# A decoder layer on eight cores: FFN pieces issued inside the last attention iterations, copies moved between engines, the last two FFN groups interleaved

### What does this kernel compute?

```python
h = x @ w_in                       # columns: gMLP u | gMLP v | q | k | v
a_out = gelu(u) * (tril(W_s) @ LN(gelu(v)) + b)      # in chunks of 128 tokens, 8 heads
b_out = sliding-window attention(rope(q), rope(k), v) # window 128, 8 q heads, 2 kv heads, sinks
mix = concat(a_out, b_out) @ w_out
x = LN1(ALPHA * x + mix)
ff = square(relu(x @ w_ff1)) @ w_ff2                  # 1024 -> 4096 -> 1024
x = LN2(ALPHA * x + ff)
```

### What was edited?

The copies of q, k and v out of PSUM go from ScalarE to VectorE. The score step D is cut into two halves by kv head; the exponentials of the first half are issued before the copy F_evac, those of the second half after it. The FFN operations are put in a list, and the first three of them (`ff1`, `ff1`, `ff2`) are issued in iterations 16 and 17 of the loop, together with the aliases and the load of the second weight slot that they need; the rest follows the loop. In the order of the FFN steps, the groups 6 and 7 alternate for each run of 512 tokens, where before group 6 was done for all tokens and then group 7.

```diff
@@ -420,10 +420,10 @@
                     last = e.matmul(ps[2][:, 0:256], l, Win[:, kc, 1536:1792], start=(kc == 0), stop=(kc == 7))
                 return last
             S.op("pe", WIN + [("XT", b)], [("ps", 0), ("ps", 1), ("ps", 2)], f)
-            S.op("act", [("ps", 2)], ["qk_k"], lambda e: e.copy(out=qk[:, 512:640], in_=ps[2][:, 0:128]))
-            S.op("act", [("ps", 2)], [("vext", vs)], lambda e: e.copy(
-                out=vext[:, vs, :, 0:64], in_=ps[2][:, 128:256].rearrange("p (h d) -> p h d", h=2)))
-            S.op("act", [("ps", 1)], ["qk_q"], lambda e: e.copy(out=qk[:, 0:512], in_=ps[1][:, :]))
+            S.op("dve", [("ps", 2)], ["qk_k"], lambda e: e.tensor_copy(qk[:, 512:640], ps[2][:, 0:128]))
+            S.op("dve", [("ps", 2)], [("vext", vs)], lambda e: e.tensor_copy(
+                vext[:, vs, :, 0:64], ps[2][:, 128:256].rearrange("p (h d) -> p h d", h=2)))
+            S.op("dve", [("ps", 1)], ["qk_q"], lambda e: e.tensor_copy(qk[:, 0:512], ps[1][:, :]))
             S.op("act", [("ps", 0)], ["vg"], lambda e: e.activation(
                 out=vg[:], in_=ps[0][:, :], func=AF.Gelu_apprx_tanh))
 
@@ -480,25 +480,25 @@
             S.op("act", [("ps", 7)], ["qT"], lambda e: e.copy(out=qT[:], in_=psT[:, 0:512]))
             S.op("act", [("ps", 7)], [("kT", s2)], lambda e: e.copy(out=kT[:, s2, :], in_=psT[:, 512:640]))
 
-        def D_pe(b):
+        def D_half(b, kv):
             cur = b % 2
             prv = 1 - cur
             mi = 0 if b == 0 else 1
 
             def f(e):
                 last = None
-                for kv in range(2):
-                    for kb, slot in ((0, prv), (1, cur)):
-                        o = ps[3 + kv * 2 + kb][:, :]
-                        e.matmul(o, kT[kv * 64:(kv + 1) * 64, slot, :], qT[kv * 64:(kv + 1) * 64, :],
-                                 start=True, stop=False)
-                        last = e.matmul(o, ident[:], mbias[:, mi, kb, :], start=False, stop=True)
+                for kb, slot in ((0, prv), (1, cur)):
+                    o = ps[3 + kv * 2 + kb][:, :]
+                    e.matmul(o, kT[kv * 64:(kv + 1) * 64, slot, :], qT[kv * 64:(kv + 1) * 64, :],
+                             start=True, stop=False)
+                    last = e.matmul(o, ident[:], mbias[:, mi, kb, :], start=False, stop=True)
                 return last
             S.op("pe", ["qT", ("kT", 0), ("kT", 1), "ident", "mbias"],
-                 [("ps", 3), ("ps", 4), ("ps", 5), ("ps", 6)], f)
-
-        def D_exp(b):
-            for jj in range(4):
+                 [("ps", 3 + kv * 2), ("ps", 4 + kv * 2)], f)
+
+        def D_exp(b, kv):
+            for kb in range(2):
+                jj = kv * 2 + kb
                 S.op("act", [("ps", 3 + jj)], [("PT", jj)], lambda e, jj=jj: e.activation(
                     out=PT[:, jj, :], in_=ps[3 + jj][:, :], func=AF.Exp, scale=0.125))
 
@@ -656,6 +656,16 @@
             ln_apply(xb, (l1g[:], "l2g"), (l1b[:], "l2b"), ("x1", b), ("pool" if b % 2 == 0 else "dve"), "act", b % NSS)
             S.dma("sp", out_d[b * 128:(b + 1) * 128, :], xb, [("x1", b)], [])
 
+        seq = [(g, tg) for g in range(NG - 2) for tg in range(4)]
+        seq += [(g, tg) for tg in range(4) for g in (NG - 2, NG - 1)]
+        p2ops = [lambda: ff1(seq[0][0], seq[0][1], 0)]
+        for i, (g, tg) in enumerate(seq):
+            if i + 1 < len(seq):
+                p2ops.append(lambda i=i: ff1(seq[i + 1][0], seq[i + 1][1], (i + 1) % 2))
+            p2ops.append(lambda i=i, g=g, tg=tg: ff2(g, tg, i % 2))
+            if tg == 3 and g + NSLOT < NG:
+                p2ops.append(lambda g=g: load_w(g + NSLOT))
+        p2ops.reverse()
         halo()
         for it in range(NB + 4):
             if 0 <= it - 3 < NB:
@@ -673,12 +683,14 @@
                 step_E(it - 2)
             if 0 <= it - 1 < NB:
                 B_pool(it - 1)
-                D_pe(it - 1)
+                D_half(it - 1, 0)
+                D_half(it - 1, 1)
+                D_exp(it - 1, 0)
             if 0 <= it - 2 < NB:
                 F_pe(it - 2)
                 F_evac(it - 2)
             if 0 <= it - 1 < NB:
-                D_exp(it - 1)
+                D_exp(it - 1, 1)
             if 0 <= it - 3 < NB:
                 step_H(it - 3)
             if it < NB:
@@ -693,22 +705,21 @@
             if it == NB - 1:
                 S.alias([("Wf1", 0), ("Wf2", 0)] + [("hT", s_, f_) for s_ in range(2) for f_ in range(4)], WIN + WU)
                 load_w(0)
-        S.alias([("Wf1", 1), ("Wf2", 1)], WOUT)
-        S.alias([("hf32", 0), ("hf32", 1)], [("uT", j) for j in range(4)])
-        load_w(1)
-        S.alias(["l2g"], ["l1g"])
-        S.alias(["l2b"], ["l1b"])
-        S.dma("sp", l1g[:], l2g_d, [], ["l2g"])
-        S.dma("sp", l1b[:], l2b_d, [], ["l2b"])
-
-        seq = [(g, tg) for g in range(NG) for tg in range(4)]
-        ff1(seq[0][0], seq[0][1], 0)
-        for i, (g, tg) in enumerate(seq):
-            if i + 1 < len(seq):
-                ff1(seq[i + 1][0], seq[i + 1][1], (i + 1) % 2)
-            ff2(g, tg, i % 2)
-            if tg == 3 and g + NSLOT < NG:
-                load_w(g + NSLOT)
+            if it == NB:
+                S.alias([("hf32", 0), ("hf32", 1)], [("uT", j) for j in range(4)])
+                p2ops.pop()()
+            if it == NB + 1:
+                S.alias([("Wf1", 1), ("Wf2", 1)], WOUT)
+                load_w(1)
+                p2ops.pop()()
+                p2ops.pop()()
+            if it == NB + 2:
+                S.alias(["l2g"], ["l1g"])
+                S.alias(["l2b"], ["l1b"])
+                S.dma("sp", l1g[:], l2g_d, [], ["l2g"])
+                S.dma("sp", l1b[:], l2b_d, [], ["l2b"])
+        while p2ops:
+            p2ops.pop()()
         while pend:
             ln2_tail(pend.pop(0))
         S.drain("sp")
```

### Where does the old version spend its time?

The page is one execution under the profiler, slowest core; times in us unless marked ns, Lnnn a source line. Parts: engine busy times, 40 slices in busy tenths (PEclk is TensorE's granted clock), DMA queues, the critical chain, the costliest instruction groups (busy, mean ns, idle before and its releaser), DMA issues.

```text
span 981.9 us, 11526 instructions; the slowest of 8 cores (973.3 to 981.9 us)
## 1 busy us (share of the span) xinstructions
PE 756.0 (77%) x3611; PEld 337.2 (34%) x3611; DVE 412.2 (42%) x819; ACT 371.0 (38%) x614; POOL 276.3 (28%) x292
## 2 busy tenths in 40 slices
PE   0138778777867786765599999999999999997650
PEld 0013233333333333322244444444444444443210
DVE  3114444444444445441133344334433344337784
ACT  1015444444454446442333333333233333333421
POOL 3233243444354435452200000000000000005887
PEclk9998777877797779766799999999999999999865
DMA  9999200000000000022512222040222222001222
GB/s 153 194 168 246 93 1 0 1 1 1 1 0 2 1 1 1 1 39 48 109 20 44 43 43 44 13 74 1 44 44 43 43 44 44 1 1 44 86 107 107
DMA packets 28924, 47.87 MB, mean 49 GB/s; under 512 B 4288, under 2 KB 17728, under 8 KB 28864
## 3 DMA queue, kind: packets, MB, share of 16 engines
q0 software_dynamic: 22816, 27.95, 18.6%
q1 hardware_dynamic: 6048, 19.17, 5.4%
HBM read 66.68 MB, written 8.39 MB: 76 GB/s over the span
## 4 chain that ended last, share of the span: by engine, by line
PE 66%; DVE 9%; issue 8%; ACT 7%; DMA 6%; POOL 3%; DVEq 0%; ACTq 0%; POOLq 0%
PE pp_ps L612 22%; PE pp_ps L633 20%; PE pp_ps L554 9%; DMA sb_arenaW<-w_in 4%; DVE sb_st L236 4%; PE pp_ps L495 3%; PE pp_ps L493 3%; PE pp_ps L403 3%; DVE sb_x L560 2%; ACT L502 2%; PE pp_ps L515 1%; PE pp_ps L418 1%; ACT sb_x L254 1%; PE pp_ps L419 1%; DVE sb_x L644 1%
## 5 line engine op out<-in xcount | busy, mean ns | idle before, releaser
L644 DVE TENSOR_TENSOR sb_x<-pp_ps,sb_x 128x512 f32<-128x512 f32 x224 | 154.7, 691 | 209.1 <-PE pp_ps L633 200.2
L616 ACT ACTIVATE sb_uT<-pp_ps 128x512 f32<-128x512 f32 x128 | 76.3, 596 | 244.2 <-PE pp_ps L612 243.6
L633 PE MATMUL pp_ps<-sb_Wout,sb_arenaW 128*128 128x512 bf16 x512 | 121.3, 395 | 25.9 <-DVE sb_x L644 25.9
L612 PE MATMUL pp_ps<-sb_x1T,sb_arenaW 128*128 128x512 bf16 x512 | 115.4, 385 | 0.0
L612 PE MATMUL pp_ps<-sb_x1T,sb_Wout 128*128 128x512 bf16 x512 | 114.6, 382 | 0.0
L633 PE MATMUL pp_ps<-sb_arenaW 128*128 128x512 bf16 x512 | 113.1, 379 | 0.0
L554 PE MATMUL pp_ps<-sb_Wout,sb_catT 128*128 128x512 bf16 x256 | 89.1, 524 | 22.4 <-ACT sb_PT L502 22.4
L254 ACT ACTIVATE sb_x<-sb_x,sb_nmr,sb_rstd 128x1024 f32<-128x1024 f32 x32 | 39.5, 1239 | 171.6 <-DVE sb_nmr L251 162.6
L618 ACT ACTIVATE sb_arenaW<-sb_uT 128x512 bf16<-128x512 f32 x128 | 80.5, 629 | 13.2 <-ACT sb_uT L616 1.9
L633 PEld LDWEIGHTS pp_ps<-sb_Wout,sb_arenaW 128*128 128x128 bf16 x512 | 50.6, 100 | 93.4 <-issue 39.5
L242 POOL TENSOR_TENSOR sb_rstd<-sb_ve,sb_mhalf 128x1 f32<-128x1 f32 x32 | 27.4, 857 | 194.7 <-DVE sb_ve L240 194.7
(11 more groups left out here) (113 smaller groups left out, 838.9 us busy)
## 6 DMA issues: line engine op xcount, KB each, us to landing
sb_x<-x SPq DMA_DIRECT2D x16, 512.0 KB, 9.9
sb_arenaW<-w_ff POOLq DMA_DIRECT2D x8, 1024.0 KB, 8.0
sb_Wout<-w_ff POOLq DMA_DIRECT2D x8, 1024.0 KB, 8.5
out<-sb_x SPq DMA_DIRECT2D x16, 512.0 KB, 2.6
sb_x1T<-xT POOLq DMA_DIRECT2D x3, 1024.0 KB, 27.6
sb_arenaW<-w_in POOLq DMA_DIRECT2D x8, 320.0 KB, 19.0
sb_Wout<-w_out POOLq DMA_DIRECT2D x8, 256.0 KB, 9.5
sb_arenaW<-w_in POOLq DMA_DIRECT2D x8, 128.0 KB, 14.3
```

Of the source, the lines that this page charges most:

```text
L612: last = e.matmul(pf[bank][:, :], Wf1[s][:, kc, fc * 128:(fc + 1) * 128], x1T[:, kc, tg * 512:(tg + 1) * 512], start=(kc == 0), stop=(kc = ...
L616: S.op("act", [("ps", 3 + bank)], [("hf32", st)], lambda e, bank=bank, st=st: e.activation(out=hf32[:, st, :], in_=pf[bank][:, :], func=AF ...
L633: last = e.matmul(pg[bank][:, :], hT[:, hs, fc, bi * 128:(bi + 1) * 128], Wf2[s][:, fc, hf * 512:(hf + 1) * 512], start=(fc == 0), stop=(f ...
L644: e.tensor_tensor(out=xb[:, hf * 512:(hf + 1) * 512], in0=pg[bank][:, :], in1=xb[:, hf * 512:(hf + 1) * 512], op=ALU.add))
```

### What were the times without the change?

| | before |
|---|---|
| time, median of 2 runs | 980.39 us (978.69 to 982.1) |
| the profiled execution's own time | 982.92 us |
| its span, slowest core | 981.9 us (cores 973.3 to 981.9) |
| TensorE busy | 756.0 us, 77% |
| VectorE busy | 412.2 us, 42% |
| ScalarE busy | 371.0 us, 38% |
| GpSimd busy | 276.3 us, 28% |
| mean granted TensorE clock of the cores | 0.869 to 0.878 |

### What did the forecast say?

Three stages were taken to bound the time: steady blocks, hand-over to the FFN phase and last FFN group. Savings of 22, 8 and 14 us sum to 44 us: 980.4 - 44 = 936 us, range 908 to 958 us.

### Faster or slower?

The edit saved 4.2% of the run time.

The changed kernel takes 940.0 us in the median where the kernel before takes 981.8 us beside it: a ratio of 0.9583, with a 95% interval from 0.9567 to 0.9599, so about 41 us faster. The two profiled executions show the same: 981.9 us of span before, 938.0 us after.

A forecast was written before the change was run, and what follows sets the result against it.

The forecast's parts named there:

- the steady blocks: First phase, each block's chain from gelu to output projection: about 1.6 us for each of some 14 blocks, 22 us.
- the hand-over: Start of the FFN phase: three pieces move into the idle stretch before it, two thirds of the gain lost, 8 us left.
- the last FFN group: End of the kernel, paced by VectorE: interleaving lets it catch up, PSUM stalls and a lone drain remain, about 14 us saved.
- the split: Steady block: halved scores start exponentials 2.2 us earlier, F_evac and step H's transposes come after them, counted as 1.5 us.
- the copies: Steady block: the copies ahead of the gelu leave ScalarE, about 0.9 us in all.
- the cast of the block behind: Steady block: this cast, fed by GpSimd, takes back perhaps 0.8 us of the gain.
- The clock: A gap that closes may raise the granted clock; no size given, left out of the sum.
- The strongest way to end slower: Exponentials delay transposes by their gain, FFN pieces add 15 us, interleaved stalls 10 us: about 1005 us; slower has chance 0.02.

The follow-up runs named there:

- the split alone: Kernel before with only the score step cut in two halves and the first half's exponentials issued ahead of F_evac: 960.64 us, ratio 0.9785.

### Why was the prediction right?

The forecast was 936 us with a range from 908 to 958 us, as the sum of 22 us in the steady blocks of the first phase, 8 us at the hand-over to the FFN and 14 us in the last FFN group; 940.0 us were measured. The direction, the total and the order of importance held, and so, in the main, did the mechanism in each stage. That the total came so close is partly luck: the first phase was under-estimated, the two later stages were over-estimated, and the errors cancelled.

**The main cause.** Most of the gain lies in the first phase, in the order of the instructions on ScalarE and TensorE. With only the score step halved and the first half's exponentials issued ahead of the copy F_evac, the kernel took 960.6 us, 21 us less than before; this is half of the whole gain. It takes both: with the halves alone it took 982.4 us (no change), with the order alone 990.0 us (7.5 us more). In the kernel before, ScalarE idled in each block (2.85 us in the block around 393 us), since F_evac, the copy of the transposed attention output out of PSUM, waited for transposes that stand behind all eight score matmuls, and the exponentials stood behind F_evac. Moving the exponentials ahead fills that hole only if they need no more than half of the scores. The next part is the three copies out of PSUM, which stood on ScalarE ahead of the gelu: with only these on VectorE the kernel took 969.5 us, 12 us less.

**The steady blocks: forecast 22 us, in the traces 35 us up to the end of block 13's output projection (428.05 to 392.89 us).** The forecast took 1.5 us a block for the split, 0.9 us for the copies, gave 0.8 us back to the cast of the block behind, and so came to 1.6 us for each of 14 blocks. On the median of the eight cores the time from the output projection of block 0 to that of block 13 fell from 310.3 to 289.3 us: 1.6 us for each of 13 blocks, as forecast. With the split alone it was 292.6 us, 1.4 us a block. The cast takes back what was foreseen: in a steady block of the kernel after, the first half of the scores has ended by 203.31 us and the exponentials wait for the cast until 204.12 us, 0.8 us.

Two things were missing. Before block 0 reaches its output projection, 6.0 us are gained on the slowest cores (106.63 to 100.61 us) and 6.7 us on the median; the sum had counted steady blocks only. And the slowest core, which sets the measured time, had lost more than the others in the profiled execution of the kernel before: 315.8 us from block 0 to block 13, where the other seven needed 309.4 to 311.6 us. The 16 matmuls of block 3's output projection took 6.4 us on it and 3.6 us on the others. In the kernel after, the eight cores lie between 287.0 and 290.0 us. So the 28.4 us between the two slowest cores (315.8 to 287.4 us) hold some 7 us that are not a gain of each block. Why one core fell behind was not tested.

The clock was left out of the sum. In the steady blocks of the median core it can be worth at most 3.7 of the 21.0 us: that is what TensorE's busy time for the same matmuls fell by (232.9 to 229.1 us), at a granted clock of 0.78 before and 0.79 after; the output projection took 5.1 us on the mean both times. A single block can differ more. The granted clock in one steady block of the kernel before and of the kernel after, on the slowest cores, with the busy times of the engines (the columns are the window, then TensorE, its weight loads, VectorE, ScalarE, GpSimd, then the clock, the share of the DMA engines and GB/s):

```profile
core 7: us, PE busy (x) PEld busy (x) DVE busy (x) ACT busy (x) POOL busy (x), PEclk, DMA share, GB/s
...
302.99:326.99 24.00, 17.41 (x90) 7.84 (x91) 10.98 (x29) 11.50 (x21) 10.71 (x12) 0.71 0.00 1
```

```profile
276.17:297.01 20.84, 16.29 (x90) 7.71 (x89) 12.54 (x31) 10.71 (x17) 10.73 (x13) 0.75 0.00 0
```

The clock is 0.71 before and 0.75 after, a mean of stretches at the lower level (1.2 GHz) and the upper one (2.4 GHz). TensorE's matmuls in a block are the same, the block has become shorter, and TensorE no longer waits right before the output projection (1.38 us before). That shorter waits raised the clock here is not shown; no run changed the clock alone. The Trainium skill, "TensorE: Matmul & The Clock Gate", section "HAM oscillation — how this bites in real kernels", says that idle gaps between bursts of matmuls send the array back to half clock, again and again; this trace agrees in so far as the clock changes from block to block, with 0.35 us for a matmul of the output projection in the block at 302.99 us before (16 in 5.61 us) and 0.23 us where it ran at the full clock (16 in 3.63 us).

**The hand-over: forecast 8 us, measured 4 us.** With the three FFN pieces alone moved into the loop the kernel took 979.5 us (ratio 0.9959). The mechanism was as forecast: the relus delay the norm of block 14, the additions that of block 15. What was mis-sized is the loss, put at two thirds: of the 21 us of matmuls that were moved (7.07, 7.07 and 6.92 us), four fifths were lost. In the whole change block 15's output projection ends 5.5 us later after that of block 13 than before (43.9 us, 38.4 us before), and the next FFN piece starts 24.5 us after it, where it was 13.3 us. The clock is not the reason: the first pieces after the wait lost 2.3 us to it after the change (9.21 us in place of 6.91 us), and 2.4 us before it (16.26 us for two).

**The last group: forecast 14 us, measured 5 to 7 us.** With the order of the last two groups alone changed the kernel took 976.6 us (ratio 0.9931, 5 to 9 us). In proportion this step was furthest off, with the hand-over. The forecast had it right that VectorE paces each run of four blocks and that three PSUM banks make TensorE wait. In the traces of the slowest cores the tail, the last two `ff2` pieces and what follows them, became 12.7 us shorter (58.3 us from 923.62 us to the end before, 45.6 us from 892.42 us to the end after). But ahead of it TensorE now loses 8.0 us more: the third run of four, which before was part of the tail, holds TensorE for 14.5 us, 7.6 us more than its matmuls need. The second run does the same, but that one had waited 7.3 us in the kernel before as well. The pieces after the two runs are slow (8.93 and 7.58 us in place of 6.91 us). The forecast named these stalls and priced them too low.

**The strongest way to end slower** was that the exponentials ahead of F_evac delay the transposes by as much as they gain. With the order alone changed and the scores left whole the kernel did end 7.5 us slower; with the halves it does not.

### What carries over to other kernels?

On an engine that runs in program order, look for the instruction whose wait is longest and at what stands behind it without needing it: issuing that work first is worth a wait in every iteration, but only if its own inputs are ready by then, so the order and the size of the producing step have to be changed together. A move of work into idle time has to be priced by what it stands ahead of on every engine it touches: 21 us of matmuls moved forward brought 4 us here. Where TensorE has gaps, the clock can move a block by more than the gap itself: the same 16 matmuls took between 3.6 and 6.6 us here. And when a gain is split up by traces, read all cores: here the slowest core of one execution had lost 5.5 us more than the median core.

### What did the hardware show beyond the forecast?

A wait can cost more in the clock than in itself. With the first exponentials issued ahead of F_evac and the scores left whole, the output projection after the projection of u took 5.76 us in place of 3.61 us for the same 16 matmuls. TensorE had been idle for 2.92 us in one piece, where in the kernel before it was idle for 0.82 and 1.79 us with 0.61 us of transposes in between.

A table load on ScalarE costs 1.28 us in these traces, and the exponential behind it begins at once (load at 204.12 us, exponential at 205.42 us). The Trainium skill, "ScalarE: Activation LUTs", section "What ACT_TABLE_LOAD costs", gives about 1.28 us for the load, which agrees, and another 1.38 us for a drain, 2.66 us in all; in these traces no such drain shows between the cast, the load and the exponential, which follow each other within 0.02 us. The measured 1.3 us decides.
